# The order of weight loads and block transfers on SyncE's queue, and the place of two exponentials on ScalarE, in a gated delta rule layer

## The chip, the cores and the metric

The kernel runs on one core of a Trainium2 chip. The metric is the device time of one execution in microseconds (us). A core has TensorE (PE in the profile) for matrix products, VectorE (DVE), ScalarE (ACT) and GpSimd (POOL) for work on elements, and SyncE (SP), which here issues all transfers. Each engine works through its own list of instructions in order, and they meet only at semaphores.

## The reference

Four stages follow one another on a state of 1024 tokens by 1024 features, all in float32: a pooling mixer, a stick-breaking attention mixer, a gated delta rule mixer and an MLP with squared ReLU. The change touches the third alone. Per head (8 heads of 128 by 128) and chunk (CHUNK is 64 in the reference; the kernel works with 8 chunks of 128 tokens) it is:

```python
proj = h @ w_in                                  # q, k, v and gate, 1024 columns each, and a, b
qkv = silu(causal_dwconv(qkv, conv_w))           # 4 taps
q = l2norm(q) * dk ** -0.5;  k = l2norm(k)
...
decay = exp(where(causal, G[..., :, None] - G[..., None, :], -inf))
kk = einsum('bhcid,bhcjd->bhcij', k, k)
tri = where(strict, b * kk * decay, 0) + eye
sol = triangular_solve(tri, rhs, lower=True, unit_diagonal=True)
...
v_new = u_c - w_c @ S;   o = qd_c @ S + qk_c @ v_new;   S = cd * S + kd_c^T @ v_new
o = rmsnorm(o, o_norm_g) * silu(gate);   out = o @ w_out
```

## The kernel before

**Precision and weights.** Every projection is computed from operands split in a high and a low part, as three products (L739 to L741 in this stage). A tile of 128 columns of weights (512 KB) is loaded by SyncE into one of two raw buffers (`load`, L298 issues it), ScalarE writes its high part (L1037, `weights_hi`), VectorE its low part (L1353, `weights_lo`), and TensorE multiplies. `load` first waits until VectorE has split the tile two before it, since the raw buffer is that tile's.

**The head loop.** Six of the eight heads run as turns of a loop (the seventh, `no_k`, and the eighth, `last`, are written out after it). In head e TensorE goes through 34 hops. At each it does a step of head e's own chain (the inverse of the unit triangular matrix by doubling from level 4 to level 6, then the recurrence over 8 chunks: K, U and S products with R, vw and St from VectorE between them), and a portion of four weight tiles' products as filler: q of head e+1, the gate of head e, v of head e+1, k of head e+2. ScalarE and VectorE follow the same numbering with their `fill(n)`: ScalarE splits weights at n = 2, 9, 18 and 27, VectorE at n = 4, 10, 18 and 30. These splits are of the gate of e, v of e+1, k of e+2 and q of e+2. In `no_k` the first three of them are left, and the third is the gate of head 7.

**Preparation of the next head.** While head e runs, head e+1 is prepared: GpSimd makes the masked decay exponents (L600, L604, `maskD`), ScalarE's `decays()` takes two exponentials (L1225 of `decay_matrix`, L1226 of `log_decay_row`), GpSimd multiplies by beta (L608), VectorE makes the system matrix in two halves (L1685, `NT0` at n = 13 and `NT1` at n = 15). `fetch_blocks()` then writes the 8 diagonal blocks to DRAM with 8 transfers (L431) and reads them back with one (L433), GpSimd inverts them (L618 to L631, `xb`), and `place_blocks()` writes the result out (L437) and sets it into `inverse` with 8 transfers (L441). TensorE waits for these at the start of head e+1.

**SyncE's order in a turn.** The waits of `load`, of `fetch_blocks` (for `NT1`) and of `place_blocks` (for `xb`) hold whatever comes behind them on this queue. `next_row` (L422) fetches the decay row for the head after; GpSimd starts on it.

**ScalarE at the levels.** The copy of the turned inverse (L1220) is made at each level and once after the last, just ahead of n = 6; the first U product (L954) waits for this last copy. At n = 4 ScalarE does silu of k and its squares (L1206, L1232).

Of the kernel before, what the change touches and what calls it, by code (L numbers as in the profile page):

```python
# [52 lines left out]
@contextmanager  # L53
def turns(engine, count, per_turn):

    with engine.Fori(0, count) as i:
        for tally, per in per_turn:
            assert tally.turn is None and tally.n == 0 or tally.turn is None
            tally.base, tally.n, tally.turn, tally.per = tally.base + tally.n, 0, i, per
        yield i  # L60
        for tally, per in per_turn:
            assert tally.n == per, (tally.n, per)
    for tally, per in per_turn:
        tally.base, tally.n, tally.turn, tally.per = tally.base + per * count, 0, None, 0
# [7 lines left out]
def build(nc, t, out):  # L72

    ctx = ExitStack()
    with ctx:
# [203 lines left out]
        def _(sp):  # L279
# [12 lines left out]
            def load(src, k, asked=None):  # L292
                slot = tile.fixed % 2

                sp.wait_ge(weights_lo, tile.value(1))
                if asked:
                    sp.sem_inc(asked, 1)
                sp.dma_start(raw[slot][:, :].rearrange("p (k n) -> p k n", k=k), src).then_inc(weights_landed[slot], 16)  # L298
                tile.add()
# [126 lines left out]
            def fetch_blocks():  # L426

                ev.wait("dve", "NT1")
                for b in range(NB):
                    r = slice(b * BLK, b * BLK + BLK)  # L430
                    sp.dma_start(nb_dram[b].rearrange("c r n -> r c n"), NT[r, :, r], allow_slow_non_contiguous=True).then_inc(blocks_saved, 16)  # L431
                sp.wait_ge(blocks_saved, nbs.add(16 * NB))
                sp.dma_start(Nb[:, :, :], nb_dram.rearrange("b c r n -> (b c) r n")).then_inc(blocks_back, 16)  # L433
            def place_blocks():

                ev.wait("pool", "xb")
                sp.dma_start(xb_dram.rearrange("b c r n -> (b c) r n"), Xb[:, :, :]).then_inc(inverse_saved, 16)  # L437
                sp.wait_ge(inverse_saved, xbs.add(16))
                for b in range(NB):
                    r = slice(b * BLK, b * BLK + BLK)  # L440
                    sp.dma_start(X[r, :, r], xb_dram[b].rearrange("c r n -> r c n"), allow_slow_non_contiguous=True).then_inc(x_blocks, 16)  # L441
            load(w_in2[:, :, D + P:D + 2 * P], KC)
            load(w_in2[:, :, P:2 * P], KC)
            fetch_blocks()
            load(w_in2[:, :, 3 * D:3 * D + P], KC)
            place_blocks()
            ev.prep = 1
            def next_row(e):
                ev.now("dve", "qd")
                sp.sem_inc(row_asked, 1)  # L450
                load_row(e + 1)
            with turns(sp, HEADS - 2, [(tile, 4), (nbs, 16 * NB), (xbs, 16)]) as e:
                ev.head = e
                next_row(e)
                load(w_in2[:, :, bass.ds(e * P + P + 2 * D, P)], KC, row_asked)
                load(w_in2[:, :, bass.ds(e * P + 2 * P + D, P)], KC, row_asked)
                load(w_in2[:, :, bass.ds(e * P + 2 * P, P)], KC, row_asked)
                fetch_blocks()
                load(w_in2[:, :, bass.ds(e * P + P + 3 * D, P)], KC, row_asked)
                place_blocks()  # L460
            ev.head = HEADS - 2
            next_row(HEADS - 2)
            load(w_in2[:, :, 3 * D - P:3 * D], KC)
            load(w_in2[:, :, 4 * D - P:4 * D], KC)
            fetch_blocks()
            place_blocks()
            load(w_out2[:, :, 0:P], KC)
            ev.head = HEADS - 1
# [557 lines left out]
        def _(act):  # L1026
# [3 lines left out]
            def split_weights(done):  # L1030

                slot = tile.fixed % 2
                tile.add()
                act.wait_ge(weights_landed[slot], landed[slot].add(16))
                if done is not None:
                    act.wait_ge(bank_full, done)
                act.activation(w_hi[slot][:, :], raw[slot][:, :], ACT.Copy).then_inc(weights_hi, 1)  # L1037
# [162 lines left out]
            def silu(buf, convolved=False):  # L1200
                sdn.add()
                if convolved:
                    act.wait_ge(conv_done, cd_in.add())
                else:
                    act.wait_ge(silu_in, sl_in.add())
                act.activation(buf[:, :], buf[:, :], ACT.Silu).then_inc(silu_done, 1)  # L1206
# [16 lines left out]
            def decays():  # L1223
                ev.wait("pool", "maskD")
                ev.did("expD", act.activation(Dm[:, :, :], Dm[:, :, :], ACT.Exp))  # L1225
                ev.did("expG", act.activation(Gb[:, :, :], Gb[:, :, :], ACT.Exp))  # L1226
# [3 lines left out]
            def squares_k(count):  # L1230
                act.wait_ge(silu_done, count)
                ev.did("sqk", act.activation(flat(k_next), kT[:, :], ACT.Square))  # L1232
            def norm_roots(which):

                squares = (qn, k_next)["qk".index(which)]
                for h in range(2):
                    ev.wait("pe", f"{which}_sum{h}")
                    ev.did(f"{which}_ln{h}", act.activation(squares[:, 4 * h:4 * h + 4, :].rearrange("p c n -> p (c n)"), psum[:, 7, :], ACT.Ln,
                                                            bias=eps_col[:, 0:1], scale=float(D)))
                ev.wait("act", f"{which}_ln1")  # L1240
                ev.did(f"{which}_root", act.activation(flat(squares), flat(squares), ACT.Exp, scale=-0.5))
            def round_mixed(k):
                act.activation(A_hi[:, k, :], y_g[:, k, :], ACT.Copy).then_inc(yg_hi, 1)
            def head(kind):
                ev.next[0] = 0
                def fill(n):
                    if n == 2 or n in (9, 18) and kind != "last" or n == 27 and kind == "full":
                        split_weights(halves.value())
                        halves.add(2)
                    if n == 21:  # L1250
                        silu(gT)
                        act.preload_act_table_set(LN_EXP)
                    if kind == "last":
                        return
                    if n == 4:
                        silu(kT, True)
                        act.preload_act_table_set(LN_EXP)
                        ev.now("pe", "scores")
                        ev.now("pool", "knc")
                        squares_k(sdn.value())  # L1260
                    if n == 7:
                        decays()
                    if n == 8:
                        norm_roots("k")
                    if n == 16:
                        silu(qT, True)
                        act.preload_act_table_set(LN_EXP)
                        squares_q()
                    if n == 19:
                        norm_roots("q")  # L1270
                    if n == 29:
                        silu(vT, True)
                        act.preload_act_table_set(LN_EXP)
                ev.prep = 1
                n = 0
                for l in range(LEVEL0, LEVELS):
                    ev.wait("pe", f"T{l - 1}")
                    ev.did(f"XT{l - 1}", copy3(flat(XT), bl(6)))
                    if l == LEVEL0:
                        ev.wait("pe", "turn_v")  # L1280
                        ev.did("vn", copy3(flat(vn), bl(2)))
                    fill(n); n += 1
                    fill(n); n += 1
                ev.wait("pe", f"T{LEVELS - 1}")
                ev.did(f"XT{LEVELS - 1}", copy3(flat(XT), bl(6)))
                while n < 30:
                    fill(n); n += 1
                ev.wait("dve", "oT")

                ev.did("osq", act.activation(vn[:, :, :], oT[:, :, :], ACT.Square))  # L1290
                if kind == "last":

                    round_mixed(0)
                    round_mixed(1)
                ev.wait("pe", "osums")
                ev.did("oln", act.activation(flat(vn), bl(6), ACT.Ln, bias=eps_col[:, 0:1], scale=float(D // P)))
                ev.wait("act", "oln")
                ev.did("ors", act.activation(flat(vn), flat(vn), ACT.Exp, scale=-0.5))
# [591 lines left out]
```

## Time and profile before

| | us |
|---|---|
| median of 3 runs | 3391.51 (3390.49 to 3398.69) |
| profiled execution, its own time | 3398.69 |
| its span | 3396.8 |
| TensorE busy in the span | 3220.3 (95%) |
| VectorE, ScalarE, GpSimd busy | 1715.8, 1043.1, 499.5 |
| delta heads 0 to 5 (us 1883.6 to 2362.9) | 79.8 to 80.1 each |

The profiled execution is the slowest of the three runs shown. Busy time counts instructions that compute; SyncE's issues stand under SPq. Numbers in a timeline are microseconds from the span's start. An instruction's own wait shows as idle time before it in brackets.

### The profile page before, as it was taken

Reading aid. Unit: us, or ns where it says so; the run is one execution under the profiler, and the core shown is the slowest. Engines: PE = TensorE matmul, PEld = TensorE weight load, DVE = VectorE, ACT = ScalarE, POOL = GpSimd, SP = SyncE. Lnnn points to the kernel's source line nnn. Section 1 sums busy time; section 2 is a strip of 40 time slices with the busy share of each in tenths; the row PEclk is TensorE's granted clock in tenths of the full one; section 3 lists DMA queues with packets and bytes.
Section 4 is the critical chain, followed back from the end, with each engine's and each line's share of the span. In section 5 each row is a group of like instructions: output and inputs, shape, how many; then the busy total and the mean of one; then the engine's idle time right before and its main releaser. Section 6 shows DMA issues by size and latency. Waiting matters only on the chain.

```text
span 3396.8 us, 41650 instructions
## 1 busy us (share of the span) xinstructions
PE 3220.3 (95%) x14898; PEld 2577.7 (76%) x14898; DVE 1715.8 (51%) x2003; ACT 1043.1 (31%) x1355; POOL 499.5 (15%) x987
## 2 busy tenths in 40 slices
PE   7999999999999999988986999999889999999997
PEld 4878787768888888867854788888766888888885
DVE  4555555647767767764233555555432424233333
ACT  3111111144444444442142344444422211111111
POOL 0000000004434444430001222222100000000000
PEclk9999999999999999998997999999879999999999
DMA  3111111121111111124103111111011111111111
GB/s 87 48 40 48 43 49 43 49 77 36 49 38 36 49 43 31 49 75 142 56 26 77 35 35 36 45 34 34 16 62 49 44 50 45 47 49 45 48 49 50
DMA packets 287548, 167.20 MB, mean 49 GB/s; under 512 B 79352, under 2 KB 273912, under 8 KB 287232
## 3 DMA queue, kind: packets, MB, share of 16 engines
q1 hardware_dynamic: 287488, 166.41, 17.1%
q8 instruction: 37, 0.61, 0.1%
q14 instruction: 23, 0.19, 0.0%
HBM read 144.33 MB, written 22.05 MB: 49 GB/s over the span
## 4 chain that ended last, share of the span: by engine, by line
PE 72%; issue 13%; DVE 8%; POOL 3%; ACT 2%; SPq 1%; DMA 1%; DVEq 0%; POOLq 0%; ACTq 0%
PE banks L680 16%; PE banks L682 16%; PE banks L681 16%; PE banks L739 4%; PE banks L741 4%; PE banks L740 4%; PE banks L689 2%; PE banks L931 1%; PE banks L872 1%; PE banks L924 1%; DVE stick_left L1460 1%; POOL beta L532 1%; DVE weights_lo L1353 1%; PE banks L699 1%; PE banks L883 1%
## 5 line engine op out<-in xcount | busy, mean ns | idle before, releaser
L739 PE MATMUL banks<-state_a_hi,weights_hi 128*128 128x512 f32 x1296 | 554.3, 428 | 20.3 <-DVE conv_in L1633 12.8
L740 PE MATMUL banks<-state_a_lo,weights_hi 128*128 128x512 f32 x1296 | 514.2, 397 | 0.0
L741 PE MATMUL banks<-state_a_hi,weights_lo 128*128 128x512 f32 x1296 | 513.7, 396 | 0.0
L680 PE MATMUL banks<-state_a_hi,weights_hi 128*128 128x512 f32 x1280 | 509.6, 398 | 4.0 <-DVE state_a_lo L1697 4.0
L681 PE MATMUL banks<-state_a_lo,weights_hi 128*128 128x512 f32 x1280 | 507.5, 397 | 0.0
L682 PE MATMUL banks<-state_a_hi,weights_lo 128*128 128x512 f32 x1280 | 507.4, 396 | 0.0
L1037 ACT ACTIVATE weights_hi<-weights_raw 128x1024 fp32r<-128x1024 f32 x225 | 237.0, 1053 | 784.6 <-PE banks L682 773.0
L1353 DVE TENSOR_TENSOR weights_lo<-weights_raw,weights_hi 128x1024 fp32r<-128x1024 f32 x225 | 287.5, 1278 | 121.0 <-ACT weights_hi L1037 118.5
L739 PEld LDWEIGHTS banks<-state_a_hi,weights_hi 128*128 128x128 f32 x1296 | 246.9, 190 | 62.2 <-DVE weights_lo L1353 13.2
L680 PEld LDWEIGHTS banks<-state_a_hi,weights_hi 128*128 128x128 f32 x1280 | 241.4, 189 | 63.8 <-DVE state_a_lo L1697 4.6
L741 PEld LDWEIGHTS banks<-state_a_hi,weights_lo 128*128 128x128 f32 x1296 | 245.1, 189 | 58.2
L681 PEld LDWEIGHTS banks<-state_a_lo,weights_hi 128*128 128x128 f32 x1280 | 241.5, 189 | 59.0 <-issue 1.0
L682 PEld LDWEIGHTS banks<-state_a_hi,weights_lo 128*128 128x128 f32 x1280 | 241.4, 189 | 58.6
L740 PEld LDWEIGHTS banks<-state_a_lo,weights_hi 128*128 128x128 f32 x1296 | 247.1, 191 | 37.6 <-issue 1.9
L682 PE MATMUL banks<-state_b_hi,weights_lo 128*128 128x512 f32 x640 | 253.1, 396 | 0.0
L680 PE MATMUL banks<-state_b_hi,weights_hi 128*128 128x512 f32 x640 | 253.1, 396 | 0.0
L681 PE MATMUL banks<-state_b_lo,weights_hi 128*128 128x512 f32 x640 | 253.1, 396 | 0.0
L1460 DVE TENSOR_TENSOR_SCAN stick_left<-stick_left,eps_column 128x128 f32<-128x128 f32 (+1 forms) x192 | 228.4, 1190 | 40.8 <-POOL beta L526 31.3
L532 POOL TENSOR_TENSOR beta<-beta,stick_left 128x128 f32<-128x128 f32 (+1 forms) x192 | 167.8, 874 | 443.9 <-DVE stick_left L1460 443.9
L1467 DVE TENSOR_TENSOR weights_T_lo<-banks,weights_T_hi 128x128 fp32r<-128x128 f32 (+1 forms) x192 | 104.3, 543 | 143.7 <-ACT weights_T_hi L1117 141.8
L1814 DVE TENSOR_TENSOR stream_again<-stream_again,banks 128x512 f32<-128x512 f32 x64 | 44.1, 689 | 251.0 <-PE banks L682 251.0
L1117 ACT ACTIVATE weights_T_hi<-banks 128x128 fp32r<-128x128 f32 (+1 forms) x192 | 94.5, 492 | 232.6 <-PE banks L769 232.6
(255 smaller groups left out, 4821.6 us busy)
## 6 DMA issues: line engine op xcount, KB each, us to landing
weights_raw<-in_mlp_w_dram SPq DMA_DIRECT2D x64, 512.0 KB, 3.9
weights_raw<-in_gdn_w_in_dram SPq DMA_DIRECT2D x33, 512.0 KB, 4.0
weights_raw<-in_pool_w_in_dram SPq DMA_DIRECT2D x32, 512.0 KB, 3.9
weights_raw<-in_sb_w_in_dram SPq DMA_DIRECT2D x32, 512.0 KB, 3.9
weights_raw<-in_pool_w_out_dram SPq DMA_DIRECT2D x16, 512.0 KB, 3.3
weights_raw<-in_sb_w_in_dram SPq DMA_DIRECT2D x32, 256.0 KB, 4.6
mixed_dram<-stick_gate SPq DMA_DIRECT2D x16, 512.0 KB, 3.3
weights_raw<-in_sb_w_out_dram SPq DMA_DIRECT2D x16, 512.0 KB, 4.9
```

What stands on the lines that cost most here:

```text
L532: ins = pool.tensor_tensor(b, b, left[c][:, HALF - w + 1:HALF + 1], ALU.mult)
L680: pe.matmul(psum[:, bank, :], whi, hi, start=(k == 0), stop=False)
L681: pe.matmul(psum[:, bank, :], whi, lo, start=False, stop=False)
L682: last = pe.matmul(psum[:, bank, :], wlo, hi, start=False, stop=(k == kc - 1))
L739: pe.matmul(psum[:, bank, :], whi, hi, start=(k == 0), stop=False)
L740: pe.matmul(psum[:, bank, :], whi, lo, start=False, stop=False)
L741: last = pe.matmul(psum[:, bank, :], wlo, hi, start=False, stop=(k == KC - 1))
L1037: act.activation(w_hi[slot][:, :], raw[slot][:, :], ACT.Copy).then_inc(weights_hi, 1)
L1117: act.activation(aT_hi[r][:, 0:w // P, c * P:c * P + P], psum[:, 5 + n % 2, 0:w].rearrange("p (j q) -> p j q", q=P), ACT.Copy).then_inc(a_ ...
L1353: dve.tensor_tensor(w_lo[slot][:, :], raw[slot][:, :], w_hi[slot][:, :].bitcast(F32), ALU.subtract).then_inc(weights_lo, 1)
L1460: dve.tensor_tensor_scan(v, v, eps_col[:, 2:3].to_broadcast([P, w]), left[c][:, HALF:HALF + 1], ALU.mult, ALU.add).then_inc(stick_scanned, 1)
L1467: dve.tensor_tensor(aT_lo[r][:, 0:w // P, c * P:c * P + P], psum[:, 5 + n % 2, 0:w].rearrange("p (j q) -> p j q", q=P), hi, ALU.subtract). ...
```

## The change

In each turn `fetch_blocks()` moves from behind the third weight load (q of e+2) to behind the first (v of e+1), and `place_blocks()` from behind the fourth load (gate of e+1) to behind the second (k of e+2). The same is done ahead of the loop and in the turn of head 6. On ScalarE `decays()` moves from n = 7 to n = 5. Nothing is added or left out.

```diff
             load(w_in2[:, :, D + P:D + 2 * P], KC)
+            fetch_blocks()
             load(w_in2[:, :, P:2 * P], KC)
-            fetch_blocks()
+            place_blocks()
             load(w_in2[:, :, 3 * D:3 * D + P], KC)
-            place_blocks()
             ev.prep = 1
...
                 next_row(e)
                 load(w_in2[:, :, bass.ds(e * P + P + 2 * D, P)], KC, row_asked)
+                fetch_blocks()
                 load(w_in2[:, :, bass.ds(e * P + 2 * P + D, P)], KC, row_asked)
+                place_blocks()
                 load(w_in2[:, :, bass.ds(e * P + 2 * P, P)], KC, row_asked)
-                fetch_blocks()
                 load(w_in2[:, :, bass.ds(e * P + P + 3 * D, P)], KC, row_asked)
-                place_blocks()
             ev.head = HEADS - 2
             next_row(HEADS - 2)
             load(w_in2[:, :, 3 * D - P:3 * D], KC)
+            fetch_blocks()
             load(w_in2[:, :, 4 * D - P:4 * D], KC)
-            fetch_blocks()
             place_blocks()
             load(w_out2[:, :, 0:P], KC)
...
-                    if n == 7:
+                    if n == 5:
                         decays()
```

## Rows read from the trace of the kernel before

**Rows 1.** The page, busy time by engine.
```profile
PE 3220.3 (95%) x14898; PEld 2577.7 (76%) x14898; DVE 1715.8 (51%) x2003; ACT 1043.1 (31%) x1355; POOL 499.5 (15%) x987
```

**Rows 2.** Windows: one head; busy us and instructions by engine, clock, DMA.
```profile
2043.60:2123.40 79.80, 78.64 (x455) 65.15 (x455) 44.48 (x62) 35.54 (x35) 19.93 (x35) 1.00 0.15 36
```

**Rows 3.** Waits of SyncE's queue, us 1880 to 2440: total, times, longest.
```profile
SPq L437 <- POOL inverse_blocks L631: 130.1, 7, 19.5
SPq L431 <- DVE system_T L1685: 84.7, 7, 26.3
```

**Rows 4.** SyncE's timeline, the head from us 2043: start, us, instruction.
```profile
2062.86 0.38 SPq L298 DMA_DIRECT2D weights_raw<-in_gdn_w_in_dram  x1
...
2095.12 0.41 SPq L298 DMA_DIRECT2D weights_raw<-in_gdn_w_in_dram  x1
2114.10 0.46 SPq L437 DMA_DIRECT2D inverse_blocks_dram<-inverse_blocks  x1
2116.02 3.62 SPq L441 DMA_DIRECT2D inverse<-inverse_blocks_dram  x8
```

**Rows 5.** VectorE's timeline in the same head.
```profile
2088.86 0.68 DVE L1685 TENSOR_TENSOR system_T<-banks,decay_times_beta 128x512 f32<-128x512 f32 x1
...
2093.39 1.23 DVE L1353 TENSOR_TENSOR weights_lo<-weights_raw,weights_hi 128x1024 fp32r<-128x1024 f32 x1 [0.32 <-ACT weights_hi L1037]
2095.18 0.35 DVE L1755 TENSOR_SCALAR delta_v_new<-banks,beta_by_token 128x128 f32<-128x128 f32 x1 [0.57 <-PE banks L954]
```

**Rows 6.** Line 298, us 2094 to 2097: from issue to landing.
```profile
DMA to landing us min/median/max: 4.2/4.2/4.2
```

**Rows 7.** ScalarE's timeline in the same head.
```profile
2067.36 1.01 ACT L1220 ACTIVATE inverse_T<-banks 128x1024 f32<-128x1024 f32 x1
...
2069.21 1.05 ACT L1226 ACTIVATE log_decay_row<-log_decay_row 128x1024 f32<-128x1024 f32 x1
...
2092.31 1.04 ACT L1037 ACTIVATE weights_hi<-weights_raw 128x1024 fp32r<-128x1024 f32 x1
...
2112.96 1.06 ACT L1206 ACTIVATE q_or_v_conv<-q_or_v_conv 128x1024 f32<-128x1024 f32 x1 [4.28 <-DVE q_or_v_conv L1642]
2114.04 1.28 ACT L1273 ACT_TABLE_LOAD   x1
2115.34 1.06 ACT L1290 ACTIVATE v_by_token<-o_T 128x1024 f32<-128x1024 f32 x1
```

**Rows 8.** TensorE's timeline in the same head.
```profile
2068.50 0.48 PE L954 MATMUL banks<-v_by_token,inverse_T 128*128 128x128 f32 x2
...
2096.29 0.38 PE L958 MATMUL banks<-delta_v_new,k_to_chunk_end 128*128 128x128 f32 x2
...
2119.66 1.88 PE L964 MATMUL banks<-v_by_token,mean_matrix 128*128 128x512 f32 x4
```

**Rows 9.** GpSimd's timeline in the same head.
```profile
2069.56 1.90 POOL L608 TENSOR_TENSOR decay_times_beta<-decay_matrix,beta_by_token 128x1024 f32<-128x1024 f32 x1 [19.63 <-ACT decay_matrix L1225]
...
2096.59 0.86 POOL L618 TENSOR_TENSOR inverse_blocks<-system_blocks_T,minus_strict_lower 64x256 f32<-64x256 f32 x1 [24.24 <-DMA system_blocks_T<-system_blocks_dram]
...
2101.42 0.28 POOL L628 TENSOR_TENSOR inverse_blocks<-inverse_blocks,inverse_blocks_outer 64x50 f32<-64x50 f32 x1 [0.18 <-POOL inverse_blocks_outer L624]
2101.88 1.09 POOL L624 TENSOR_TENSOR inverse_blocks_outer<-inverse_blocks 64x54 f32<-64x54 f32 x1 [0.18 <-POOL inverse_blocks L628]
```

**Rows 10.** TensorE's timeline and window in an earlier stage: an idle, the clock.
```profile
189.76 0.47 PE L680 MATMUL banks<-pool_y_hi,weights_hi 128*128 128x512 f32 x1 [2.50 <-DVE pool_y_lo L1445]
...
191.20:194.60 3.40, 3.40 (x10) 2.63 (x9) 1.37 (x2) 0.00 (x0) 0.00 (x0) 0.50 0.30 80
```

**Rows 11.** SyncE's timeline ahead of the first head.
```profile
1856.48 0.57 SPq L298 DMA_DIRECT2D weights_raw<-in_gdn_w_in_dram  x1
```

**Rows 12.** ScalarE's timeline ahead of the first head.
```profile
1867.53 1.04 ACT L1037 ACTIVATE weights_hi<-weights_raw 128x1024 fp32r<-128x1024 f32 x1
```

**Rows 13.** TensorE's waits, us 1870 to 2540: total, times, longest.
```profile
PE banks L924 <- DMA inverse<-inverse_blocks_dram: 1.6, 1, 1.6
```

## The prediction

> **What bounds the kernel now.** I read the page first: TensorE is busy 95% of the span [rows 1], so only work that TensorE loses, or time in which it stands, moves the end. Next the delta layer, head by head: in one head of 79.80 us TensorE is busy 78.64, at the full granted clock of 1.00 [rows 2]. The heads are bound by TensorE's own list, in which a recurrence step and a portion of filler products alternate, and no waiting time is left in it to win. Last the queue that the change reorders: in the seven heads, SyncE waited seven times for GpSimd's last block instruction and seven times for VectorE's system matrix, each time for the producer and never for a weight buffer [rows 3]. `fetch_blocks` and `place_blocks` already start the moment their data exist. Moving them up the list can't start them sooner; it can only make the loads behind them late.
>
> **Weight load of k, behind `fetch_blocks`.** Times here are of the head that starts at us 2043. Before, k of e+2 was issued at 2062.86. Now it stands behind the fetch, where before the gate's load stood, so it takes that place: 2095.12, which is 6.3 us after NT1 begins at 2088.86 [rows 4, 5]. A load at this very place took 4.2 us to land [rows 6], so k is there at 2099.3. ScalarE's split at n = 18 ran at 2092.31 [rows 7] and is now 7.0 us late. VectorE's low part followed the high part's start by 1.08 us (2093.39) and holds up what is queued behind it, `vw4` of the recurrence at 2095.18 [rows 5]. It becomes 2099.3 + 1.08 + 1.23 = 2101.6, and with its own 0.35 us ends at 2102.0. TensorE's product that waits for it ran at 2096.29 [rows 8]: it stands for 5.7 us, 5.5 if the load takes 4.0. I take 5.6. The cover that hid this load was 29 us of lead; nothing else stands in for it. This holds for heads 0 to 5, and for head 6, where the load behind the fetch is gate 7, split at the same n = 18. Bounds: 5.0 and 6.4 (0.6 us less landing, 0.8 more).
>
> **Weight load of q, behind `place_blocks`.** ScalarE splits it at n = 27, ahead of silu of v, a table load and the square of the output, and TensorE's `osums` waits for that square. Placing goes by GpSimd, whose inversion begins with the landed blocks at 2096.59 [rows 9] and ended before with the save at 2114.10 [rows 4], 17.5 us. Five of its 29 instructions fall beside VectorE work and take together 4.1 us more than their quick twins, as 1.09 against 0.28 us [rows 9]. VectorE's work now comes 5.6 us later, so that I count two such meetings (the late low part, and q's scaling) and 2.1 us saved: save at 2112.0. From save to the end of placing are 5.54 us (2114.10 to 2116.02 + 3.62) [rows 4]. The load of q is issued at about 2117.9, lands 4.2 later at 2122.1, and then ScalarE needs 1.04 + 1.28 + 1.06 + 1.28 + 1.06 us (split, table, silu, table, square) [rows 7]: 2127.8. `osums` ran at 2119.66 [rows 8], so it is 8.1 us late. This contains the 5.6 of the first wait and adds 2.5. VectorE's low part of q becomes possible at 2123.1, a microsecond behind its shifted place, and is covered by its wait for the scores. The gate's load goes out right behind q's and is wanted some 12 us into the next head: nothing. Only the six full heads have this wait; head 6 loads the output weights there. Bounds: 0 beyond the first wait, if silu and square are not the last to come, and 4.6 if GpSimd gets no quicker.
>
> The page SBUF — State Buffer of the Trainium skill, section Who interferes with whom, says that a VectorE `tensor_tensor` with both inputs in SBUF shuts GpSimd's reads out for its whole length. By it the 2.1 us saved stands; if 17.5 us were GpSimd's own pace instead, the sum would be 6 x 2.1 = 12.6 us higher. The trace agrees with the rule: the 1.09 us lasts until VectorE's instruction ends.
>
> **The two exponentials.** At n = 7 they ran behind the last turned copy, which began at 2067.36; the second began at 2069.21, so copy and first exponential take 1.85 us, 0.93 each [rows 7]. At n = 5 both stand ahead of the copy, and k's squares before them end only as the copy begins, so the copy is 1.9 us late. TensorE's first U product began 0.1 us after the copy ended, at 2068.50 [rows 8]: it follows at once, 1.9 us in each of seven heads. Their input (maskD) is ready long before, so they don't wait. What comes sooner is beta's product on GpSimd (2069.56, 1.90 us) [rows 9], and its readers come much later, NT1 at 2088.86 and NT0 two steps ahead of it [rows 5]: gain nothing. Bounds: 1.5 and 1.9, before the clock.
>
> **The clock.** In an earlier stage TensorE stood 2.50 us, and then 3.40 us of dense products ran at a granted 0.50, 1.2 instead of 2.4 GHz [rows 10]: 1.7 us of work lost. The same idle stands four times, with this after three of them. After 5.6 us I expect 1.7 us lost in each head; in the full heads the 2.5 us of the late q load cover it, in head 6 nothing does. For the 1.9 us wait no row is as short; between 0 and 1.7 I take 0.5.
>
> **Ahead of the loop** the load behind the fetch is q of head 1, at 1856.48 [rows 11] plus 4.2 landed at 1860.7, and its split ran at 1867.53 [rows 12]: covered by 7 us. Nothing.
>
> **Sum.** Full head 1.9 + 0.5 + 8.1 = 10.5, six are 63.0. Head 6: 1.9 + 0.5 + 5.6 + 1.7 = 9.7. Together 72.7 us. The profiled execution took 3398.69, which would become 3471.4; it is 7.2 above the median of the runs shown, so the median goes from 3391.51 to 3464.
>
> **Rivals.**
> - The clock falls at every wait. To the sum come 1.2 more at the copy and 1.7 behind the late `osums`, 2.9 in six heads and 1.2 in head 6: 91.3, time 3483. For it: an idle of 2.50 us was enough three times of four. Against: 1.9 is shorter, and TensorE works densely around it. The section HAM oscillation — how this bites in real kernels of the page TensorE: Matmul & The Clock Gate in the Trainium skill describes such a kernel, throttled anew by the wait in every turn.
> - GpSimd keeps its 17.5 us: 85.3, time 3477. For it: the low part and q's scaling still meet it.
> - The late loads are hidden, since some other buffer or order I misread lets VectorE pass; then the copy alone costs, 7 x 1.9 = 13.3 us, time 3405. Against: the split stands ahead of `vw4` on a queue that works in order [rows 5].
> - Faster: beta's product comes 1.9 us sooner, and if NT0 waited for it, seven heads would win up to 13.3 us, 3378. It decides only where NT0 waits, and it doesn't: GpSimd is done at 2071.5, 17 us ahead of NT1, and NT0 is only two steps before that. The waits on placed blocks that a sooner place could shorten come to 1.6 us in all [rows 13].
> - The reorder does nothing, as both moved transfers wait for their producers, and the copy's delay is lost in filler: 3391. Against: TensorE's list is full, there is no slack to lose it in [rows 2].
>
> **How the numbers follow.** A run of this kernel can tell 0.3% (10 us) from no change. Chances: the forecast, with its own spread of 3445 to 3476, 0.64; clock at every wait 0.14; GpSimd no quicker 0.09; copy alone 0.07; faster 0.03; no change 0.03. All but the last two are slower by over 0.3%. The low end takes the lower bounds, 7 x (1.5 + 5.0) = 45.5: 3437. The high end takes GpSimd unchanged with the clock lost at each wait: 6 x (3.6 + 10.2 + 1.7) + 3.6 + 7.3 = 103.9: 3495. I keep 3437 to 3494, which leaves out the copy alone and the unchanged cases, 0.13.
>
> **What would show it.** Right: heads of about 90 us instead of 79.8; L958 or its weight load waiting some 5.6 us for `delta_v_new` once a head; VectorE's L1353 waiting for `weights_hi` and ScalarE's L1037 for the DMA of `weights_raw`; L964 waiting 1 to 3 us for `v_by_token`; L954 waiting for `inverse_T` by 1.9 us; stretches at 0.50 clock in the heads. Wrong: TensorE waits for VectorE unchanged, or load k issued before NT1. The forecast fails most easily in the late chain, where GpSimd's pace, the landing and the clock overlap, and in whether one head's delay shortens another wait.

## The result, and the profile after

The changed kernel takes 3470.05 us (median of 4, 3469.46 to 3471.9), the kernel before 3392.79 in the same comparison (median of 4): ratio 1.0226, 95% interval 1.0208 to 1.0244, 77.3 us slower. The forecast was 3464, 72.7 us slower, in a range of 3437 to 3494. The profiled execution has a span of 3469.1 us against 3396.8.

The page of the kernel after, busy time by engine (answers to [rows 1]):

```profile
PE 3236.1 (93%) x14898; PEld 2585.4 (75%) x14898; DVE 1716.9 (49%) x2003; ACT 1043.0 (30%) x1355; POOL 486.7 (14%) x987
```

Of the whole span, TensorE's share falls from 95% to 93%: what is lost is time in which it stands, and 15.8 us in which the same 14898 products run longer.

Windows of the third and fourth head and of head 6 after (us; busy us and instructions of PE, PEld, DVE, ACT, POOL; clock; DMA; GB/s). Each begins at a head's first product of L924:

```profile
2067.40:2158.10 90.70, 81.98 (x456) 67.26 (x456) 44.81 (x62) 35.56 (x35) 18.42 (x35) 0.96 0.12 31
2158.10:2250.30 92.20, 83.38 (x456) 68.33 (x455) 44.80 (x62) 35.50 (x35) 18.41 (x35) 0.94 0.12 31
2431.20:2519.30 88.10, 73.35 (x408) 60.23 (x406) 43.19 (x60) 33.72 (x34) 18.07 (x35) 0.92 0.10 25
```

Before, the head in [rows 2] had 79.80 us at a clock of 1.00. By the first L924 of each head, the six full heads now take 93.5, 90.1, 90.7, 92.2, 89.9 and 91.0 us, 68.2 more than before together, and head 6 takes 88.1, 10.2 more than its 77.9. That is 78.5 us over seven heads; what follows them is 6 us shorter in this execution (949.8 against 956.0). The last head accounts for most of it: up to the first product of the output projection it takes 74.9 us instead of 79.4, at a mean clock of 0.75 instead of 0.67, with the same work.

SyncE's timeline after, the head that starts at us 2067.4 (24 us further on than in [rows 4]):

```profile
2115.19 3.65 SPq L431 DMA_DIRECT2D system_blocks_dram<-system_T  x8
2119.96 0.47 SPq L433 DMA_DIRECT2D system_blocks_T<-system_blocks_dram  x1
2120.78 0.40 SPq L298 DMA_DIRECT2D weights_raw<-in_gdn_w_in_dram  x1
2137.35 0.46 SPq L437 DMA_DIRECT2D inverse_blocks_dram<-inverse_blocks  x1
2139.28 3.62 SPq L441 DMA_DIRECT2D inverse<-inverse_blocks_dram  x8
2143.24 1.14 SPq L298 DMA_DIRECT2D weights_raw<-in_gdn_w_in_dram  x2
```

The load behind the fetch is k's now, 53.4 us into the head where before it went out 19.2 us in. The last row is q's and the gate's load together, behind the placing.

ScalarE's timeline after, same head (answers to [rows 7]):

```profile
2091.09 1.04 ACT L1225 ACTIVATE decay_matrix<-decay_matrix 128x1024 f32<-128x1024 f32 x1
2092.04 1.04 ACT L1226 ACTIVATE log_decay_row<-log_decay_row 128x1024 f32<-128x1024 f32 x1
2092.98 1.00 ACT L1220 ACTIVATE inverse_T<-banks 128x1024 f32<-128x1024 f32 x1
...
2124.78 1.06 ACT L1037 ACTIVATE weights_hi<-weights_raw 128x1024 fp32r<-128x1024 f32 x1 [6.75 <-DMA weights_raw<-in_gdn_w_in_dram]
...
2147.32 1.06 ACT L1037 ACTIVATE weights_hi<-weights_raw 128x1024 fp32r<-128x1024 f32 x1 [8.94 <-DMA weights_raw<-in_gdn_w_in_dram]
...
2152.07 1.06 ACT L1290 ACTIVATE v_by_token<-o_T 128x1024 f32<-128x1024 f32 x1
```

Both exponentials stand ahead of the last turned copy (L1220), and both late loads show as waits of L1037 for the DMA, 6.75 and 8.94 us.

VectorE's and TensorE's timelines after (answer to [rows 5] and [rows 8]):

```profile
2125.86 1.23 DVE L1353 TENSOR_TENSOR weights_lo<-weights_raw,weights_hi 128x1024 fp32r<-128x1024 f32 x1 [7.17 <-ACT weights_hi L1037]
2127.01 0.35 DVE L1755 TENSOR_SCALAR delta_v_new<-banks,beta_by_token 128x128 f32<-128x128 f32 x1
```

```profile
2094.11 0.48 PE L954 MATMUL banks<-v_by_token,inverse_T 128*128 128x128 f32 x2 [1.88 <-ACT inverse_T L1220]
...
2127.41 0.80 PE L958 MATMUL banks<-delta_v_new,k_to_chunk_end 128*128 128x128 f32 x2 [5.33 <-DVE delta_v_new L1755]
...
2154.23 1.88 PE L964 MATMUL banks<-v_by_token,mean_matrix 128*128 128x512 f32 x4
```

From the head's start, L954 stands 1.9 us later than before, L958 7.4 us (1.9 + 5.5) and L964, `osums`, 10.9 us. L964 waits for nothing here: the output's square ended at 2153.13, 1.1 us ahead of it. Over the six full heads this lead is 0.9 to 1.1 us in three, 2.4 in one, and 0.05 us in heads 1 and 4, where TensorE and the square come together. ScalarE's and TensorE's timelines in head 1:

```profile
2062.35 1.06 ACT L1290 ACTIVATE v_by_token<-o_T 128x1024 f32<-128x1024 f32 x1
...
2063.46 1.98 PE L964 MATMUL banks<-v_by_token,mean_matrix 128*128 128x512 f32 x4
```

TensorE's waits after, us 1880 to 2520 (total, times, longest). L964 doesn't appear among them; its longest wait is the 0.1 us in head 1:

```profile
PE banks L958 <- DVE delta_v_new L1755: 41.6, 15, 6.6
PE banks L954 <- ACT inverse_T L1220: 13.1, 7, 1.9
```

A window of the kernel after, six microseconds in the head that starts at us 2067.4, beginning 0.4 us before TensorE goes on after the long wait:

```profile
2127.00:2133.00 6.00, 5.59 (x14) 3.98 (x15) 1.29 (x4) 0.07 (x1) 3.68 (x14) 0.50 0.00 0
```

GpSimd's timeline after, where VectorE's late low part meets the inversion (answers to [rows 9]):

```profile
2122.26 0.84 POOL L618 TENSOR_TENSOR inverse_blocks<-system_blocks_T,minus_strict_lower 64x256 f32<-64x256 f32 x1 [27.09 <-DMA system_blocks_T<-system_blocks_dram]
...
2125.72 0.25 POOL L624 TENSOR_TENSOR inverse_blocks_outer<-inverse_blocks 64x44 f32<-64x44 f32 x1 [0.18 <-POOL inverse_blocks L628]
2126.15 1.07 POOL L628 TENSOR_TENSOR inverse_blocks<-inverse_blocks,inverse_blocks_outer 64x44 f32<-64x44 f32 x1 [0.18 <-POOL inverse_blocks_outer L624]
```

The inversion, from its first instruction to the save, takes 15.1 us instead of 17.5.

### The profile page after: what moved, and what is told of

Read it like the earlier page. It is cut to its first block, busy times and chain, and to the rows that moved or that the text cites. A ratio compares the mean times of both kernels' runs of the same rounds, so it can differ in the third digit from the quotient of the medians.

```text
span 3469.1 us, 41656 instructions
## 1 busy us (share of the span) xinstructions
PE 3236.1 (93%) x14898; PEld 2585.4 (75%) x14898; DVE 1716.9 (49%) x2003; ACT 1043.0 (30%) x1355; POOL 486.7 (14%) x987
## 3 DMA queue, kind: packets, MB, share of 16 engines
q1 hardware_dynamic: 287488, 166.41, 16.7%
## 4 chain that ended last, share of the span: by engine, by line
PE 66%; issue 14%; DVE 9%; ACT 3%; POOL 3%; SPq 2%; DMA 2%; DVEq 0%; POOLq 0%; ACTq 0%
PE banks L680 16%; PE banks L682 15%; PE banks L681 15%; PE banks L739 3%; PE banks L741 3%; PE banks L740 3%; PE banks L689 2%; DVE stick_left L1460 1%; PE banks L924 1%; PE banks L872 1%; DVE weights_lo L1353 1%; POOL beta L532 1%; PE banks L931 1%; PE banks L699 1%; DMA weights_raw<-in_gdn_w_in_dram 1%
## 5 line engine op out<-in xcount | busy, mean ns | idle before, releaser
L1037 ACT ACTIVATE weights_hi<-weights_raw 128x1024 fp32r<-128x1024 f32 x225 | 237.1, 1054 | 876.8 <-PE banks L682 771.6
L682 PEld LDWEIGHTS banks<-state_a_hi,weights_lo 128*128 128x128 f32 x1280 | 240.9, 188 | 58.3
```

The costliest lines, as they stand in the source:

```text
L682: last = pe.matmul(psum[:, bank, :], wlo, hi, start=False, stop=(k == kc - 1))
```

## The experiments

All were compared with the kernel before on the same chip; the first four share one set of its runs (median 3394.36 us), the last four another (3392.32).

**The exponentials alone.** SyncE's order as before.

```diff
-                    if n == 7:
+                    if n == 5:
                         decays()
```

> Order of SyncE as before, only the two exponentials at n = 5. Theory (they put the last turned copy off by 1.9 us in seven heads, and in two of the seven the clock then drops for 3.4 us, as in the profile after): 13.3 + 3.4 = 16.7 us slower than before, about 3410 us. Rival (TensorE's filler takes the delay up, and the whole loss is the queue's): within 3 us of before.

Measured 3407.97 us, ratio 1.0043 (1.0029 to 1.0057), 13.6 us slower. Waits of TensorE in one head of this kernel:

```profile
PE banks L954 <- ACT inverse_T L1220: 1.9, 1, 1.9
```

Windows of two of its heads:

```profile
2210.90:2294.20 83.30, 80.26 (x456) 66.42 (x456) 44.49 (x62) 35.57 (x35) 20.03 (x35) 0.98 0.14 35
2294.20:2375.90 81.70, 78.64 (x456) 65.32 (x456) 44.52 (x62) 35.54 (x35) 20.21 (x35) 1.00 0.14 35
```

The copy's delay shows in every head; one with the full clock lasts 81.7 us, 1.9 more than before, and the first of the two shown, with a stretch of 3.4 us at 0.50 in it, 83.3. One more head of the seven has such a stretch, as expected. The sum over the heads is 16.7 us, the time 3 less than expected and within what the interval allows.

**The exponentials just behind the copy.** The same line with `n == 6`.

> Order of SyncE as before, the two exponentials at n = 6, the first place behind the last turned copy. Theory (what costs is standing ahead of the copy): as before, within 5 us. Rival (any earlier place costs, since it delays what ScalarE has to do next): 7 us or more slower.

Measured 3391.88 us, ratio 0.9995 (0.9985 to 1.0004): no difference. The exponentials may come sooner at no cost; only standing ahead of the copy costs. Nor does it gain anything.

**SyncE's order alone.** As the changed kernel, with `n == 7`.

> SyncE's order as after, the exponentials at n = 7 as before. Theory now (each of seven heads stands 5.5 us for the late split of the load behind the fetch and then loses 3.4 us to 6.8 us at half clock; the late load of q is hidden behind both): 7 x 8.9 = 62 us slower, about 3455 us. Rival (the prediction's sum: 8.1 in six heads by the late load of q, 7.3 in head 6): 56 us slower, 3449 us, with TensorE waiting for the output's square (L964).

Measured 3458.78 us, ratio 1.0191 (1.0174 to 1.0208), 64.4 us slower. With the exponentials' 13.6 this makes 78.0, and both together cost 77.3: the two parts add up. Its full heads take 88.7 to 89.6 us, 8.9 to 9.0 more than before except the first. TensorE's waits over the seven heads:

```profile
PE banks L958 <- DVE delta_v_new L1755: 41.0, 15, 6.1
```

**Only k late.** Fetch behind the first load, placing behind all four; head 6 as in the changed kernel.

```diff
                 load(... v of e+1 ...)
+                fetch_blocks()
                 load(... k of e+2 ...)
                 load(... q of e+2 ...)
-                fetch_blocks()
                 load(... gate of e+1 ...)
                 place_blocks()
```

> Fetch behind the first load, so k of e+2 is late, but q and the gate are loaded ahead of the placing, so q is in time; exponentials at n = 7. Theory now (late q is hidden by the first wait and its clock): the same as the order alone, within 5 us. Rival (the late q adds 2.5 us in each of six heads, as predicted): about 15 us less than the order alone.

Measured 3456.71 us, ratio 1.0184 (1.0167 to 1.0201), within 2.1 us of the order alone. Its heads take the same 88.8 us. So the late q, with k late, costs nothing, and the rival's 15 us are ruled out.

**Only q late.** k in time, head 6 as before.

```diff
                 load(... v of e+1 ...)
                 load(... k of e+2 ...)
-                load(... q of e+2 ...)
                 fetch_blocks()
-                load(... gate of e+1 ...)
                 place_blocks()
+                load(... q of e+2 ...)
+                load(... gate of e+1 ...)
```

> Fetch and placing both behind the second load: k in time, q of e+2 behind the placing; exponentials at n = 7; head 6 as before. Theory (q's chain by itself binds at the end of the head: with GpSimd at its 17.5 us, save 2114.1, placed 2119.6, landed about 2124.2, square done about 2130.0 where osums stood at 2119.7): 10.3 us and 1.7 to 3.4 us of clock in each of six heads, 72 to 82 us slower, about as much as both late loads together. Rival (a late q costs little, since in the profile after nothing waits for it): within 10 us of before.

Measured 3472.14 us, ratio 1.0233 (1.0213 to 1.0254), 79.8 us slower: alone the late q costs more than the late k alone (62.4), and about as much as both with the exponentials (77.3). The gate's load stands behind the placing too here, but ScalarE's split of it doesn't wait. TensorE's wait in one head, and the clock around it:

```profile
PE banks L964 <- ACT v_by_token L1290: 10.2, 1, 10.2
...
2150.70:2160.90 10.20, 4.36 (x6) 2.19 (x7) 4.09 (x4) 6.27 (x6) 0.22 (x1) 0.50 0.40 115
```

The 10.2 us at L964 are those expected (10.3); its heads take 92.4 us, so the clock takes the other 2.4. The two late loads don't add: both together cost 64.4 us. They are two deadlines in one head, and the first wait moves the second deadline out.

**k late, TensorE kept busy.** As only k late, with spare products whose results nobody reads.

```diff
                     ev.did(f"U{c}", ...)
                     fill()
+                    if c == 4 and kind != "last":
+                        for _ in range(22):
+                            pe.matmul(psum[:, 6, :], A_hi[:, 0, 0:P], A_hi[:, 0, 0:HALF], start=True, stop=True, skip_group_check=True)
```

> As k late only, but TensorE does 22 spare products of 128x512 (0.23 us each, 5.1 us) into a free bank of PSUM between U4 and the wait for vw4 in heads 0 to 6. Their results are used nowhere. Theory (the half clock comes from standing still and costs 3.4 us a head): the wait is filled, no stretch at 0.50 follows, 7 x 3.4 = 24 us faster than k late only in spite of 154 more products. Rival (the clock isn't what costs): the same as k late only or slower.

Measured 3439.0 us, ratio 1.0134 (1.0117 to 1.0151), 17.7 us faster than k late alone, or 15.7 with each against its own runs of the kernel before, with 154 more products. TensorE's timeline at the place (here the wait stands at L961, three lines down), and a window over the six full heads:

```profile
2279.68 5.15 PE L958 MATMUL banks<-state_a_hi 128*128 128x512 f32 x22
2285.51 0.49 PE L961 MATMUL banks<-delta_v_new,k_to_chunk_end 128*128 128x128 f32 x2 [0.68 <-DVE delta_v_new L1758]
...
1883.00:2400.00 517.00, 503.56 (x2856) 415.89 (x2854) 267.13 (x371) 213.19 (x204) 110.14 (x210) 1.00 0.13 34
```

The same window of k late only, where the clock is 0.96:

```profile
1883.00:2400.00 517.00, 471.13 (x2632) 386.75 (x2632) 253.71 (x355) 205.26 (x197) 107.44 (x209) 0.96 0.13 34
```

Standing still costs more than its length, and that part can be had back while the wait stays. A head takes 86.1 instead of 88.8 us: 2.7 us, not the 3.4 expected. Head 4 of each, counted from 0, shows where: the product behind the wait comes 58.4 us into the head in this kernel and 58.3 in k late only, so TensorE goes on no sooner. Behind it the head takes 27.7 us here, 30.2 with k late only and 27.2 before. The clock is thus worth 2.5 to 3.0 us: half a microsecond over the kernel before stays here with the clock whole, and its cause wasn't looked into.

**Both late, TensorE kept busy.** The order alone with the same products.

> As the order alone, with the same 22 spare products. Theory (without the loss of clock the late q is uncovered: its chain ends 7.9 us late against 5.5 us of the first wait): six heads at 7.9 and one at 5.5, 53 us slower than before, some 15 us slower than k late busy, with TensorE waiting about 2.4 us a head for the output's square (L964). Rival (late q doesn't bind at all): equal to k late busy.

Measured 3464.39 us, ratio 1.0203 (1.0185 to 1.0221): 72.1 us slower than before, 25.4 slower than k late busy where 15 were expected, and 5.6 slower than the same order without the spare products (7.7 with each against its own runs of the kernel before). So the direction is the theory's, the size isn't. Around the start of head 4 (us 2243.97) TensorE waits twice, at the end of head 3 and early in head 4:

```profile
PE banks L967 <- ACT v_by_token L1293: 1.7, 1, 1.7
PE banks L931 <- DVE inverse_step L1741: 1.7, 1, 1.7
```

VectorE's and GpSimd's timelines there:

```profile
2244.32 2.79 DVE L1781 TENSOR_TENSOR o_T<-o_T,v_by_token 128x1024 f32<-128x1024 f32 x1 [4.37 <-ACT v_by_token L1301]
2247.27 1.87 DVE L1786 SCALAR_TENSOR_TENSOR delta_mixed<-o_T,o_norm_gain,delta_gate 128x1024 f32 x1 [0.16 <-DVE o_T L1781]
...
2244.14 1.90 POOL L600 TENSOR_TENSOR decay_matrix<-log_decay_row,log_decay_by_token 128x1024 f32<-128x1024 f32 x1 [13.72 <-DMA log_decay_row<-log_decay_dram]
2246.26 1.80 POOL L604 TENSOR_SCALAR_AFFINE_SELECT decay_matrix<-decay_matrix 128x1024 f32<-128x1024 f32 x1 [0.23 <-POOL decay_matrix L600]
```

The first wait is the late square (L967 is L964 of before). The second was not in the theory: VectorE's product of output and norm (L1781, 1.23 us before) takes 2.79 us, beside GpSimd's subtraction for the next head, which had begun just ahead of it, and the next is longer too. The first level's mask then comes late to L931. The decay row is fetched when the decayed q is done, which the late square doesn't delay, so the two meet. One head later VectorE starts first, and it is GpSimd's subtraction that is longer:

```profile
2334.27 1.23 DVE L1781 TENSOR_TENSOR o_T<-o_T,v_by_token 128x1024 f32<-128x1024 f32 x1 [4.44 <-ACT v_by_token L1301]
...
2334.43 2.82 POOL L600 TENSOR_TENSOR decay_matrix<-log_decay_row,log_decay_by_token 128x1024 f32<-128x1024 f32 x1 [14.13 <-DMA log_decay_row<-log_decay_dram]
```

That GpSimd holds VectorE up is read from the times of these rows; no run takes the one away alone.

The clock was not whole in this run either. The waits for the square are 1.7 to 2.2 us, and behind three of the six a stretch of 3.4 us at 0.50 follows. TensorE's timeline and a window at the end of head 2:

```profile
2149.63 2.77 PE L967 MATMUL banks<-v_by_token,mean_matrix 128*128 128x512 f32 x4 [1.88 <-ACT v_by_token L1293]
...
2150.70:2154.10 3.40, 3.40 (x8) 2.00 (x7) 0.00 (x0) 1.63 (x2) 0.00 (x0) 0.50 0.95 267
```

The heads with such a stretch last 91.4, 91.5 and 90.8 us, the other full ones 88.6 to 90.0. In the profiles the seven heads take 26.8 us more than in k late busy: 11.3 are waits at L967, 5.3 waits at L931, some 5 the clock behind L967 (an estimate, 3 x 1.7), and 3.2 head 6, where no such wait stands but 3.4 us at 0.50 follow the wait for `vw4`. About 2 us stay unexplained.

**Fetch ahead of q, placing ahead of the gate.** Order v, k, fetch, q, placing, gate in the six turns.

> Order v, k, fetch, q, placing, gate in the six turns; exponentials at n = 7. Both block transfers stand further up than before, but each load still has some microseconds until its split (q would land near 2099 and is split at 2106, the gate near 2124 and is split some 11 us into the next head). Theory (only a load that misses its split costs; the moved transfers gain nothing): as before within 4 us. Rival (the place of the transfers itself matters, for better or worse): 5 us or more away.

Measured 3392.65 us, ratio 0.9996 (0.9986 to 1.0005): no difference. Both block transfers stand further up, and neither comes sooner, as both wait for their data; both loads still meet their splits.

## Why the prediction was right, and which terms were off

**The queue.** Right. The fetch and the placing started on their producers before, and after the change too. SyncE stood for them with loads behind it. One reading was off: "never for a weight buffer" holds for the waits at the fetch and the placing, but the queue did wait for weight buffers, at `load` itself (waits of the kernel before, us 1880 to 2440):

```profile
SPq L297 <- DVE weights_lo L1353: 211.9, 12, 19.7
```

These waits ended before NT1 was ready, so the sum didn't rest on them; after the change they no longer stand in the list.

**The late load of k.** Right in mechanism and size: 5.6 us a head, of which the profile shows 5.3 to 5.7 at L958 in six of the seven heads (6.6 in head 0), and 5.5 as the shift from the head's start. Landing was 3.9 us instead of 4.2.

**The exponentials.** Right: 1.9 us at L954 in seven heads (13.1 in all), beside two stretches of lost clock where 0.5 us a head had been allowed, 2 x 1.7 over 7.

**The late load of q.** This step failed. "It is 8.1 us late. This contains the 5.6 of the first wait and adds 2.5", and of the clock: "in the full heads the 2.5 us of the late q load cover it". The chain itself was well timed: in the head from us 2067 GpSimd saved after 15.1 us where the prediction had 15.4, and the square ended 7.9 us late, beyond the exponentials' shift, against 8.1. But TensorE came later than that there. It had lost 5.5 and then, mostly at half clock, 3.4 more, 8.9 together, so that the q load was what lay covered, by 1.1 us. In heads 1 and 4, where TensorE lost 2.4 to 2.5 us behind the wait, it reached L964 as the square ended and waited 0.1 us at most. The 2.5 us that the step adds appear in none of the six. The run with only k late shows it: 2.1 us less than the order alone, where the step gives 15.

**The clock.** The mis-sized term that belongs to it: 1.7 us after the wait was taken from a 2.50 us idle [rows 10], and with the wait of 5.3 us or more each head had 6.8 us at 0.50 (head 0 had 10.2). The stretch began 0.6 to 2.9 us before the wait ended (4.3 in head 0), so that 3.9 to 6.2 us of it fell on products, and behind the wait the full heads lost 2.4 to 3.5 us where 1.7 had been put. Filled with work, the head gets 2.7 us back. In four of the six full heads TensorE's loss passed the q chain's, so that the clock and not the chain ends the head; in two they end together.

**The sum.** A full head was put at 10.5 and took 11.4 in the mean: 10.1 to 11.2 more than before in four of them, 12.4 and 13.5 in the two with a stretch of lost clock after the copy. Head 6 was put at 9.7 and took 10.2. 72.7 became 78.5 over the heads and 77.3 in the comparison. That it is so near is partly luck: 2.5 for the q chain, which cost nothing, and up to 3.5 for the clock stand in the same place.

**The rivals.** The clock at every wait did not come about: five of seven heads kept it at the copy, and L964 waited 0.1 us at most. GpSimd did get quicker. By the Trainium skill, SBUF — State Buffer, section Who interferes with whom, a VectorE instruction with two inputs in SBUF contends with a GpSimd instruction that reads SBUF. The trace agrees again: 1.07 us beside the late low part, which had begun 0.3 us before it, against 0.25 for its twin. The case of a copy alone is the run of the exponentials alone, 13.6 us. Nothing was gained in any run by earlier transfers or exponentials.

## What to carry to other kernels

On a queue that works in order, ask of each entry moved up what it waits for: if it waits for its data already, moving it gains nothing, and each entry put behind it gets its wait. Two deadlines missed in one turn need not add up: the first wait moves the second deadline, so compare the ends of the chains, lost clock included, and expect that mending one uncovers the other. A stall of TensorE can cost more than it lasts, as those of 5 us and more did here; price its clock from a row with an idle as long as the one expected, and give it a range, as heads with the same wait lost 2.4 to 3.5 us.

## What the runs showed of the hardware

TensorE's granted clock stood at 0.50 (1.2 GHz) for 6.8 us, in head 0 for 10.2, with the waits of 5.3 us or more in the changed kernel, and from before the wait ended. Behind waits of 1.7 to 2.2 us it was 3.4 us or nothing: after two of the seven of 1.9 us at L954, and with both loads late and the spare products after three of six at L967 (1.85, 1.88 and 2.20 us, while 1.87, 1.78 and 1.69 had none), so the length of the wait alone doesn't tell which. These are shorter than the idle of [rows 10]. GpSimd and VectorE each ran longer beside the other, whichever came second: in the kernel before, GpSimd's subtraction (L600) took 2.4 to 2.6 us where a VectorE product of two SBUF tiles had begun ahead of it, and 1.9 in head 0, where none had; where GpSimd started first, VectorE's product took 2.79 us instead of 1.23.
